# Decoder block on eight cores: where the bf16 weight copies are written, how a bias is added, and the last supertile in token halves

### What does this kernel compute?

```python
h = rms_norm(x, g_mixer)
q, k, v, ret_gate, su, sv, sgu_gate, merge_ret, merge_sgu = split(h @ w_in)      # 1024 -> 8192
q, k = rotary(q), rotary(k)
ret = unit_norm(retention(q, k, v)) * silu(ret_gate)       # chunks of 128 tokens, recurrent state
mixed = tril(ws) @ unit_norm(gelu(sv)) + bs                # per group, chunks of 128 tokens
sgu = gelu(su) * mixed * silu(sgu_gate)
merged = sigmoid(merge_ret) * (ret @ w_ret_out) + sigmoid(merge_sgu) * (sgu @ w_sgu_out)
x = x + merged @ w_out
x = x + sigmoid(rms_norm(x, g_ple) @ w_ple_gate) * (p @ w_ple_proj)
return rms_norm(x, g_final)
```

### What was edited?

COPY_AT has only 0 and 1: with the gate blocks counted where they run, twelve copies are written in the time of each of the first two supertiles and none later, and 34 blocks come from `wall`, where it was 48. DMA_TURNS goes from 3 to 2, so supertile 2 turns k and the retention output by DMA transposes and not on TensorE. In supertiles 0 and 1 (BIAS_ROWS = 2) the bias is added by a 512-column matmul of an all-ones `ones` with `brow` (bias high and low in rows 0 and 1, zero elsewhere), and the small DMAs around `v8` and `vbuf` are left out; from supertile 2 on they run as before. In the last supertile the gate, projection, squares, root, final scaling and stores each run on 256 tokens at a time, first half and then second half, each store being 128 x 2 x 256.

```diff
-COPY_AT = [2, 2, 1, 1, 0, 0, 0, 0, 2, 2, 2, 2, 1, 1, 1, 1, 0, 0, 0, 0, 2, 2, 1, 1]
+COPY_AT = [1, 1, 1, 1, 0, 0, 0, 0, 0, 0, 0, 0, 1, 1, 1, 1, 0, 0, 0, 0, 1, 1, 0, 0]
...
-DMA_TURNS = 3
+DMA_TURNS = 2
+
+
+BIAS_ROWS = 2
...
-    for m in range(8):
-        take(("eg", nst - 1, m))
-        take(("ep", nst - 1, m))
-    take(("nf", nst - 1))
+    for th in range(2):
+        for m in range(8):
+            take(("lg", th, m))
+            take(("lp", th, m))
+            if th == 1 and m == 4:
+                take(("nl", 0))
+    take(("nl", 1))
...
-        one2 = sb("one2", [2, 1024], BF16)
+        ones = sb("ones", [128, 128], BF16)
+        brow = sb("brow", [128, 512], BF16)
...
+            def last_gate(th, m):
+
+                s = nst - 1
+                h1 = hTv(s)
+                b = B_PG + m // 4
+                w = blk(s, b)
+                if th == 0 and m % 4 == 0:
+                    h.wait_ge(*slot_in(s, b))
+                o = claim("lg", th, m)
+                for kt in range(8):
+                    if th == 0 and m == 0:
+                        h.wait_ge(h1_done, 8 * s + kt + 1)
+                    ins = h.matmul(o[:, 0:256], lhsT=w[:, kt, chunk(m % 4)], rhs=h1[:, kt, tok(th)], start=(kt == 0), stop=(kt == 7))
+                done(ins, "lg", th, m)
+                if th == 0 and m == 0:
+                    h.wait_ge(p_in[s % 2], 16 * (s // 2 + 1))
+                o = claim("lp", th, m)
+                pt = v3(PT[:, s % 2], 2, 512)
+                for k2 in range(2):
+                    ins = h.matmul(o[:, 0:256], lhsT=wpp[:, k2, chunk(m)], rhs=pt[:, k2, tok(th)], start=(k2 == 0), stop=(k2 == 1))
+                done(ins, "lp", th, m)
+
+            def last_mean(th):
+                q = last_norm(th)
+                o = claim("nl", th)
+                h.wait_ge(acc_done, added(q, 7))
+                done(h.matmul(o[:, 0:256], lhsT=mean[:], rhs=ACC[:, last_norm(0) % 2, tok(th)], start=True, stop=True), "nl", th)
...
-                    h.wait_ge(bias_in, 32)
-                h.wait_ge(ones_in, 16 * (s + 1))
+                    h.wait_ge(const_dve, 8)
+                if s < BIAS_ROWS:
+                    h.wait_ge(svn_done, 4 * s + 4)
+                else:
+                    h.wait_ge(bias_in, 16)
+                    h.wait_ge(ones_in, 16 * (s - BIAS_ROWS + 1))
                 for dt in range(8):
                     g = dt // 2
                     o = claim("mix", s, dt)
+                    if s < BIAS_ROWS:
+                        h.matmul(v3(o, 4, 128), lhsT=ones[:], rhs=brow[:, chunk(g)].unsqueeze(1).to_broadcast([128, 4, 128]),
+                                 start=True, stop=False)
+                        for c in range(NCH):
+                            ins = h.matmul(o[:, chunk(c)], lhsT=vbuf[:, c, chunk(dt)], rhs=wsT[:, chunk(g)], start=False,
+                                           stop=(c == NCH - 1))
+                        done(ins, "mix", s, dt)
+                        continue
...
-            for m in range(8):
-                e_st(nst - 1, m)
-            mean_square("f", nst - 1)
+            for th in range(2):
+                for m in range(8):
+                    last_gate(th, m)
+                    if th == 1 and m == 4:
+                        last_mean(0)
+            last_mean(1)
...
+            def last_evict(th, m):
+                k, _ = U[("lg", th, m)]
+                if m >= 4:
+                    h.wait_ge(xadd_done, last_add(th, m) - 4)
+                h.wait_ge(*full("lg", th, m))
+                h.activation(out=F2[:, m % 4, tok(th)], in_=bank[k][:, 0:256], func=AF.Sigmoid).then_inc(bank_evac[k], 1)
+
+            def last_sq(th, m):
+                n = 8 * last_norm(th) + m
+                h.wait_ge(acc_done, added((n - 4) // 8, (n - 4) % 8))
+                h.wait_ge(xadd_done, last_add(th, m))
+                h.activation(out=SQ[:, n % 4, tok(th)], in_=Xr[:, m, tok(th)], func=AF.Square).then_inc(sq_done, 1)
+
+            def last_root(th):
+                k, _ = U[("nl", th)]
+                h.wait_ge(*full("nl", th))
+                h.activation(out=bank[k][:, 0:256], in_=bank[k][:, 0:256], func=AF.Ln, bias=eps[:]).then_inc(ln_done, 1)
+                h.wait_ge(ln_done, last_norm(th) + 1)
+                h.activation(out=RR[:, last_norm(0) % 2, tok(th)], in_=bank[k][:, 0:256], func=AF.Exp, scale=-0.5).then_inc(bank_evac[k], 1)
+
+            for th in range(2):
+                for m in range(8):
+                    last_evict(th, m)
+                    if m >= 1:
+                        last_sq(th, m - 1)
+                if th == 1:
+                    last_root(0)
+                last_sq(th, 7)
+            last_root(1)
...
+                h.tensor_copy(out=brow[0:2, :], in_=lo2).then_inc(const_dve, 1)
+                h.wait_ge(const_dve, 7)
+                h.tensor_copy(out=brow[0:1, :], in_=hi2[0:1, :]).then_inc(const_dve, 1)
...
+            def last_ple(th, m):
+                k, _ = U[("lp", th, m)]
+                h.wait_ge(*evac("lg", th, m))
+                h.wait_ge(*full("lp", th, m))
+                h.tensor_tensor(out=F2[:, m % 4, tok(th)], in0=bank[k][:, 0:256], in1=F2[:, m % 4, tok(th)],
+                                op=ALU.mult).then_inc(bank_evac[k], 1)
+
+            def last_square(th, m):
+                q = last_norm(th)
+                h.wait_ge(sq_done, 8 * q + m + 1)
+                a = ACC[:, last_norm(0) % 2, tok(th)]
+                if m == 1:
+                    h.tensor_tensor(out=a, in0=SQ[:, (8 * q) % 4, tok(th)], in1=SQ[:, (8 * q + 1) % 4, tok(th)],
+                                    op=ALU.add).then_inc(acc_done, 1)
+                else:
+                    h.wait_ge(acc_done, added(q, m - 1))
+                    h.tensor_tensor(out=a, in0=a, in1=SQ[:, (8 * q + m) % 4, tok(th)], op=ALU.add).then_inc(acc_done, 1)
+
+            def last_out(th, m):
+                if m == 0:
+                    h.wait_ge(sq_done, 8 * last_norm(th) + 8)
+                h.scalar_tensor_tensor(out=Xr[:, m, tok(th)], in0=Xr[:, m, tok(th)], scalar=gpk[:, G_F + m:G_F + m + 1],
+                                       in1=RR[:, last_norm(0) % 2, tok(th)], op0=ALU.mult, op1=ALU.mult).then_inc(xo_done, 1)
+
             for m in range(8):
-                ple(s, m)
+                last_ple(0, m)
                 if m >= 3:
-                    add_square("f", s, m - 2)
-            add_square("f", s, 6)
-            add_square("f", s, 7)
-            root("f", s)
+                    last_square(0, m - 2)
+            last_ple(1, 0)
+            last_square(0, 6)
+            last_ple(1, 1)
+            last_square(0, 7)
+            last_ple(1, 2)
+            for m in range(3, 8):
+                last_ple(1, m)
+                last_square(1, m - 2)
+            last_square(1, 6)
+            h.wait_ge(*evac("nl", 0))
+            last_out(0, 0)
+            last_square(1, 7)
+            for m in range(1, 8):
+                last_out(0, m)
+            h.wait_ge(*evac("nl", 1))
             for m in range(8):
-                out_piece(s, m)
+                last_out(1, m)
...
-                for b in range(B_V + 1, B_MR0):
+                for b in range(B_V + 1, B_RG + 1):
                     behind(s, b)
                 load_p(s)
                 if s == 0:
                     h.dma_start(out=wpp[:], in_=wpp_d[:, :, :]).then_inc(wpp_in, 16)
                 for c in range(NCH):
                     ret_root(s, c)
+                    if c == 0:
+                        behind(s, B_RG + 1)
...
-            s = nst - 1
-            for m in range(8):
-                x2_piece(s, m)
-            for m in range(0, 8, 2):
-                h.wait_ge(xo_done, 8 * s + m + 1)
-                h.dma_start(out=out_d[s, :, m, :], in_=Xr[:, m, :]).then_inc(last_even[m // 2], 16)
-            for j in range(4):
-                h.wait_ge(last_even[j], 16)
+
+            def last_x2(th, m):
+                h.wait_ge(*evac("lp", th, m))
+                h.tensor_tensor(out=Xr[:, m, tok(th)], in0=Xr[:, m, tok(th)], in1=F2[:, m % 4, tok(th)], op=ALU.add).then_inc(xadd_done, 1)
+
+            for th in range(2):
+                for m in range(8):
+                    last_x2(th, m)
+            for j in range(0, 4, 2):
+                h.wait_ge(xo_done, last_add(1, 2 * j + 1))
+                h.dma_start(out=out_d[nst - 1, :, 2 * j:2 * j + 2, tok(1)], in_=Xr[:, 2 * j:2 * j + 2, tok(1)]).then_inc(last_half[j], 16)
+            for j in range(0, 4, 2):
+                h.wait_ge(last_half[j], 16)
...
-                if s == 0:
-                    h.wait_ge(const_dve, 6)
-                    h.dma_start(out=wsT[126:127, :], in_=hi2).then_inc(bias_in, 16)
-                    h.dma_start(out=wsT[127:128, :], in_=lo2).then_inc(bias_in, 16)
+                if s == BIAS_ROWS:
+                    h.wait_ge(*full("mix", s - 1, 7))
```

(58 more changed lines are left out.)

### Where does the old version spend its time?

One profiled execution on the slowest core, in us unless ns is written; L12 is line 12 of the kernel. 1 busy time (PEld: TensorE's weight loads), 2 busy tenths in 40 slices (PEclk: granted clock), 3 DMA queues, 4 the chain that ended last, 5 costly groups with the idle time before them and its releaser, 6 DMA issues.

```text
span 2993.8 us, 47192 instructions; the slowest of 8 cores (2971.9 to 2993.8 us)
## 1 busy us (share of the span) xinstructions
PE 2900.0 (97%) x14540; PEld 1377.9 (46%) x14540; DVE 1900.3 (63%) x3990; ACT 1092.3 (36%) x1677; POOL 436.5 (15%) x441
## 2 busy tenths in 40 slices
PE   8799899999999999999999999999999999999995
PEld 3344444445444454444445444444444445444442
DVE  5456645667576675766667576676757667576654
ACT  2324333344342433424244342433424244342422
POOL 2112112021020201102021110201102020110201
PEclk9999999999999999999999999999999999999997
DMA  9998987758476474846648375574846647475461
GB/s 186 185 193 184 236 192 182 232 189 249 154 215 188 154 236 153 250 150 196 204 147 253 142 226 176 182 216 145 254 156 197 202 157 240 144 241 159 149 198 70
DMA packets 153026, 567.60 MB, mean 190 GB/s; under 512 B 79185, under 2 KB 79185, under 8 KB 92882
## 3 DMA queue, kind: packets, MB, share of 16 engines
q1 hardware_dynamic: 138642, 477.00, 49.7%
q0 software_dynamic: 14144, 87.60, 14.4%
HBM read 543.34 MB, written 58.72 MB: 201 GB/s over the span
## 4 chain that ended last, share of the span: by engine, by line
PE 88%; DMA 8%; DVE 2%; issue 1%; ACT 0%; SPq 0%; POOL 0%; DVEq 0%; ACTq 0%; POOLq 0%
PE bank L396 38%; PE bank L386 23%; PE bank L505 7%; PE bank L421 6%; PE bank L492 5%; DMA ring<-wall 3%; DMA Fp<-xt 2%; PE bank L514 2%; PE bank L479 2%; DMA wsc<-ring 1%; DMA v<-vbuf 1%; PE bank L446 1%; PE bank L447 1%; PE bank L556 1%; PE bank L455 1%
## 5 line engine op out<-in xcount | busy, mean ns | idle before, releaser
L396 PE MATMUL bank<-hT,ring 128*128 128x512 bf16 x3584 | 792.5, 380 | 13.8 <-DMA ring<-wall 8.8
L386 PE MATMUL bank<-ring,hT 128*128 128x512 bf16 x3584 | 793.6, 381 | 1.3 <-DMA ring<-wall 1.3
L396 PEld LDWEIGHTS bank<-hT,ring 128*128 128x128 bf16 x3584 | 349.7, 98 | 427.2 <-issue 22.0
L386 PEld LDWEIGHTS bank<-ring,hT 128*128 128x128 bf16 x3584 | 350.4, 98 | 423.6 <-issue 11.9
L608 ACT ACTIVATE SQ<-Xr 128x512 bf16<-128x512 f32 x256 | 160.7, 630 | 590.1 <-DVE Xr L951 506.7
L1076 POOL TENSOR_TENSOR Xr<-Xr,F 128x512 f32<-128x512 f32 x128 | 165.2, 1295 | 976.8 <-DVE F L773 976.8
L505 PE MATMUL bank<-hT,ring 128*128 128x512 bf16 x1024 | 245.6, 382 | 6.0 <-DVE hT L760 4.4
L396 PE MATMUL bank<-gu,ring 128*128 128x512 bf16 x1024 | 236.7, 379 | 0.0
L396 PE MATMUL bank<-retT,ring 128*128 128x512 bf16 x1024 | 234.1, 379 | 0.0
L421 PE MATMUL bank<-hT,ring 128*128 128x512 bf16 x1024 | 226.9, 379 | 2.8 <-DMA ring<-wall 2.0
L773 DVE TENSOR_TENSOR F<-bank,F 128x512 f32<-128x512 f32 x128 | 88.5, 692 | 208.7 <-ACT F L641 208.7
(11 more groups left out here) (98 smaller groups left out, 3290.9 us busy)
## 6 DMA issues: line engine op xcount, KB each, us to landing
ring<-wsc SPq DMA_DIRECT2D x336, 1024.0 KB, 6.0
ring<-wall POOLq DMA_DIRECT2D x48, 1024.0 KB, 17.7
Fp<-xt SPq DMA_DIRECT2D x64, 512.0 KB, 6.1
out<-Xr POOLq DMA_DIRECT2D x30, 1024.0 KB, 9.5
Xr<-xt SPq DMA_DIRECT2D x30, 1024.0 KB, 9.2
wsc<-ring SPq DMA_DIRECT2D x24, 1024.0 KB, 15.4
cs<-cstab SPq DMA_DIRECT2D x16, 896.0 KB, 6.9
pT<-pt POOLq DMA_DIRECT2D x16, 256.0 KB, 13.9
```

The lines of the kernel that those rows point to most:

```text
L386: ins = h.matmul(o, lhsT=hv[:, kt, chunk(c)], rhs=w[:, kt, :], start=(kt == 0), stop=(kt == 7))
L396: ins = h.matmul(o, lhsT=w[:, kt, chunk(m)], rhs=src[:, kt, :], start=(kt == 0), stop=(kt == 7))
```

### How fast was the old version?

| what | value |
|---|---|
| time, median of 3 runs | 2995.56 us (2994.04 to 2995.56) |
| the profiled execution: time / span of the slowest core | 2995.33 us / 2993.8 us |
| spans of the eight cores | 2971.9 to 2993.8 us |
| TensorE matmuls busy | 2900.0 us (97%) |
| TensorE, mixing matmuls (L556) waiting for the DMA vbuf<-one, 0 to 640 us | 20.8 us in 3 waits, longest 8.5 |
| TensorE, mean matmuls (L404) waiting for ACC, 0 to 640 us | 15.0 us in 3 waits, longest 8.1 |
| TensorE waiting for ring<-wall, 0 to 640 us | 13.2 us in 9 waits |
| ring<-wall, 0 to 640 us | 48 of 1024 KB (as written), median 17.7 us to landing |
| wsc<-ring, 0 to 640 us | 24 of 1024 KB, median 15.4 us |
| ring<-wsc, 0 to 640 us | 28 of 1024 KB, median 8.3 us |

### Faster or slower?

About level: a run takes 0.17% more time than it did.

The changed kernel took 2999.81 us (median of 22 runs), the kernel before 2995.56 us; the ratio is 1.0017, 95% interval 1.001 to 1.0024. (The comparison leaves out disturbed runs, in which the cores of one die had a lower clock.) The forecast was 2981 us, so the change cost about 5 us where 15 us less were expected. In the profiled executions the slowest core went from 2993.8 to 2997.9 us, and the mean of the eight spans from 2983.7 to 2992.7 us, since the cores' spans had spread over 22 us and now spread over 14: on the mean of the cores the change costs 9.0 us.

What follows compares the result with a forecast made beforehand. TensorE was taken to bound the kernel from the fourth supertile on, the weight stream and what waits behind it the first three. About 11 us less at the start and 3 to 4 at the end made 15 less: 2981 us, range 2968 to 2993.

Steps and rivals of the forecast that it cites:

- the 179 us of the supertiles behind the third: From the fourth supertile on, TensorE is busy all the time, 179 us per supertile; the change acts only elsewhere.
- The first supertile was to be 6 to 10 us longer: First supertile: four more copies add 11.7 us at DMA share 0.98, the ones wait (about 8 us) goes; 6 to 10 longer.
- The second supertile was to be 8 to 10 us shorter: Second supertile: six more copies cost 5 us net, bf16 prefetch saves 13, small DMAs go; 8 to 10 us shorter.
- this way to a slower kernel: First supertile grows 12 us, second's copies hold ring slots for as much, against 14 gained: 3005 us; slower had chance 0.06.
- The third was to lose its 9 to 10 us of excess: Third supertile: without casts, copies and TensorE transposes its DMA share falls to the fourth's; 9 to 10 us of excess go.
- not 45: First three supertiles: 198, 196 and 188 us, together 45 us too much against 179 us each.
- The sum for the start: First three supertiles together, bias matmuls (3 us) mostly falling into existing waits: about 11 us less.
- The end was to be 3 to 4 us shorter: Path after the last gate matmul: 13 us becomes about 8.5 with halves; after 256-column matmul costs, net 3 to 4 less.
- the 1 to 2 expected: Last supertile: matmuls of 256 columns give back 1 to 2 us of the gain from halves.

### Why was the prediction wrong?

**The main cause: a numbering that the change shifted.** The forecast took the 179 us of the supertiles behind the third as a constant and looked at the change only where its conditions name a supertile. That step failed. The kernel gives its matmul groups the eight PSUM banks (where TensorE's results go) by a running number, and the retention matmuls of the first chunk always claim banks 3 and 4. Dropping the five groups of supertile 2's transposes moved all later groups by five banks. The last ret_gate group then lay in bank 4, which the retention matmuls claim 0.4 us of TensorE work later. They waited 0.9 us for its Silu eviction and started 1.1 us later than before, once per supertile: 178.6 us became 179.7, 13 us over the twelve from the fourth to the fifteenth. Three runs show it. The kernel before, with nothing but its bank numbers moved in the same way, took 3010.6 us, 14 us more (ratio 1.0048). The changed kernel, with five numbers skipped so that its later groups lie in the banks of before, took 2991.7 us, and with its DMA_TURNS put back to 3 it took 2990.5, both 10 us under the change by their ratios (0.9984 and 0.9983 against 1.0017), and in both the wait is gone. So the numbering accounts for the loss: without it the change is by its ratio 5 us faster than the kernel before and not 5 slower (0.9973 to 0.9995 with the old banks; 0.9957 to 1.0009, which includes no difference, with the constant put back). But the gain that is left hardly shows on the mean of the cores: that is 2983.7 us before, 2984.6 with the old banks and 2982.6 with the constant put back. Of the 24 us between the forecast (15 less) and the mean of the cores (9.0 more), these twelve supertiles make 13.2, the first three 7.3 and the last one 3.3. The Trainium skill (Perfetto Trace Analysis, under Optimizing Tensor Performance, Matmuls) says that independent matmul groups should rotate through different PSUM banks, so that an eviction overlaps the next group's matmuls. The trace agrees and adds that rotating is not enough where some banks are fixed: both kernels rotate, and in one of them the rotation meets the fixed bank at its youngest group.

**The first supertile was to be 6 to 10 us longer** from four more copies at a saturated DMA: right, and just past the upper edge. It is 10.3 us longer as the mean of the cores. The traffic's price held: a cast costs 6.1 us of all engines per MB written and a copy or a bf16 load 3.0, four copies 12 us, and the DMA share is 1.02. The wait for the ones (8.5 us) disappeared and was filled by waits for the ring: with the bias by matmul and the copies of before, TensorE waited 17.9 us for the ring in this supertile, where it had waited 11.3, and the supertile took 194.3 us, before 193.8. The Trainium skill (DMA: Bandwidth & Descriptors, under Issuing engines are not separate DMA queues) says that what the engines issue runs on the same 16 DMA engines and interleaves. The trace agrees: with the bias by matmul in both and four more copies on SyncE's queue, TensorE waited 31.9 us in this supertile for the casting loads of GpSimd's, and 17.9 without them (both with DMA_TURNS 3, each on its slowest core; 25.6 in the changed kernel, 17.2 + 7.2 + 1.2).

**The second supertile was to be 8 to 10 us shorter: this step failed.** It is 0.8 us shorter. The gain was there: with the bias by matmul and the old copies it took 191.5 us, against 201.1. But twelve copies and twelve casts in it took it to 200.1 (200.3 in the change), though it moves on average less than the DMA engines can (share 0.87). The forecast had subtracted the casts that it sheds and the small DMAs' waits as if they were independent. They are not. The new copies alone made the second supertile 5.0 us shorter, the bias by matmul alone 9.6, and both together 1.0 (all with DMA_TURNS 3). While TensorE waited for the small DMAs, the ring filled, and without that rest the ring's own delays come to light: 0.7 us of waits for it in the kernel before, 7.4 with the bias by matmul, 17.8 in the change. What holds up the ring can be read in the chain of waits of the changed kernel (start us, us):

```profile
217.50 14.20 DMA ring<-wall
231.77 17.43 DMA wsc<-ring
249.24 0.48 issue
249.73 22.03 DMA ring<-wall
```

A block lands, its copy is written for 17.4 us, and only then is the next block loaded into one of the four slots, which takes 22.0 us more; TensorE goes on at 272.1. In the kernel before, the chain of this supertile has no copy in it. No run changed the number of slots. The forecast had named this way to a slower kernel (copies in the second supertile that hold up ring slots), and gave a slower kernel a chance of 0.06; with the bias by matmul in both, the new copy plan cost 8.6 us here.

**The third was to lose its 9 to 10 us of excess.** It lost 13.2, being 179.7 us with a wait for the bank in it. The direction and cause were right, the size too small. The forecast took its 188 us from a slice of core 3 from 434 to 622 us, but on that core the third supertile ran from 420.1 to 618.4 us and took 198.3, and the mean of the cores was 192.9, 14.3 over the steady 178.6. So the excess of the first three was 61.5 us on that core and 52 on the mean, not 45. Taking the transposes off TensorE gave 3.2 us of the 13.2.

**The sum for the start was to be -11 us.** It was -3.7 (10.3 - 0.8 - 13.2), and 0.0 with the transposes left on TensorE. Put on top of the bias by matmul, the new copy plan made the three supertiles 10.5 and 8.6 us longer and 19.2 us shorter: -0.1 in sum. Put alone on the kernel before it gave -2.2, and that kernel took 2990.7 us (ratio 0.9965, 0.9938 to 0.9992), the lowest ratio of all that were run. Moving the copies earlier moved their cost earlier. Of the fourteen casts that it saves, counted where the blocks run, ten come out of the third supertile, with ten copies, and there only 14 us could be won; four come out of the second; and the copies moved fall in the two that had no room, four more in the first and six in the second. All queues together were busy for 35 us less of all engines, and the three supertiles got 3.7 us shorter.

**The end was to be 3 to 4 us shorter.** At equal copies and banks it is the same to 0.1 us. This step failed too. The path behind the last gate matmul went from 13.4 to 11.9 us, not to 8.5: the first half's root (a table load of 1.28 us, then two operations) stands behind a square that waits for GpSimd, and then 16 half-width pieces of 0.4 us are in line on VectorE, 6.6 us where eight full ones took 5.4. The gate's 256-column matmuls gave back 1.1 us of the 1 to 2 expected: 22.8 us from the first weight load to the end of the last gate matmul, before 21.6.

### What carries over to other kernels?

Where buffers are given out by a running number, any group that is added or left out in one stage renumbers all that follows. So compare the steady stage of two versions first, to a tenth of a microsecond: here a loss of 0.6% that was alike on every core was not traffic, and the list of waits names the pair of engines.

A stage with waits for a slow path can hide the waits of other paths behind it. Sum the savings only after asking what each stage waits for once the first wait is gone, and measure work that is moved earlier in the stage that receives it as well as in the one that loses it.

Halving the last stage's tiles helps only as far as no engine on the path gets more time in total from it; here VectorE did.

### What did the runs show of the hardware that was not expected?

The landing of one small transfer, the 16 KB of ones in the third supertile, followed what was in flight beside it. With the bias by matmul and the old copies it landed after 20.3 us, at a DMA share of 0.77, and TensorE waited 18.1 us for it; in the changed kernel, in the same form at a share of 0.58, it was issued at 497.5 us and the matmuls behind it started at 503.3 without a wait for it. Its form (64 pieces of 128 elements, before 8 full rows of 1024) may count too: in the kernel before, at a share of 0.80, it was issued at 493.5 us and the matmuls started at 502.0, after a wait of 6.4 us. No run changed the form alone.

The cores of one chip differ by 22 us in the kernel before, nearly all of it in the first three supertiles (578 to 597 us), and not at all from the fourth to the fifteenth (178.6 us on each). The slowest core's time is a maximum over eight different starts, so the mean of the cores is the better measure of a change in this part: the new copy plan alone took 2.9 us off it, and 5.3 us off the slowest span.
